# Rotation tables of a state-space layer from sines instead of a ladder of powers, and the C and B tables moved from GpSimd to VectorE

## The chip, the cores and the metric

The kernel runs on all 8 cores of one Trainium2 chip, in fp32. Each core makes 64 of the 512 rows of the output, and much that all rows need is computed by every core. The time is that of the slowest core, in microseconds (us). Engines: PE is TensorE, DVE is VectorE, ACT is ScalarE, POOL is GpSimd, SP issues most DMAs.

## The reference

One layer over x (512 x 1024) with 256 context tokens before it:

```
mod  = silu(c) @ w_mod + b_mod                       # 6 x 1024, also for c_ctx
h    = modulate(rmsnorm(x), ...)                     # also of the context
cq, ckv, kr, u, gl = split(h @ w_in)
a    = attention(q(cq), k(ckv, kr), v(ckv)) @ w_o     # 8 heads, QK norm, rotary
lam_bar = exp(lam * dt);  b_bar = (lam_bar - 1) / lam * b
xs   = scan x_t = lam_bar x_(t-1) + b_bar u_t         # complex, forward and backward
s    = glu(gelu(Re(c xs) + d u) @ w_glu)
x    = x + g1 * ((sig(ga) a + sig(gs) s) @ w_out);  x = x + g2 * conv_ffn(...)
```

## The kernel before

**Stages, in PE's order.** The modulation's first third (`mod1`, 8 panels); h transposed; ckv and kr of all tokens; six tiles of u; cq, ukv (12 half tiles), uq, 8 gate panels; q and k transposed; attention, head by head; then the state space in NB = 4 blocks of 8 groups; wo, glu, wout, then the gated MLP. The last two thirds of the modulation (`mod2`, 16 panels) are DVE's: it multiplies each panel with a spread row, 2 instructions a panel. Weights come as 1 MB panels through a ring of slots of 8 KB a partition, filled by SP in the order of `STREAM`; a load waits until the panel before it in its slot was read.

**The state space.** The scan runs over chunks of 8 tokens, NK = 96 chunks in both directions. Each chunk step is a complex rotation times a real decay, so the kernel turns the inputs by the tables E (cosine and sine of 8 theta times the chunk's number; `EE[0]` for blocks 0 and 1, `EE[1]` for blocks 2 and 3, each 2 x 1536 values a partition), runs a real scan, and turns back. For each block there are a table BP (b_bar times powers of lam_bar; four times three products of 512 values) and a table CP (c times powers; two times six products of 576 values). They depend on weights alone, and are made wherever an engine has time.

**Who makes them before.** POOL raises 8 theta to powers 1, 2, 4 ... 64 (`cmul`, in `zp`) from 20 us on, and DVE doubles `EE[0]` level by level behind it (`e_level`, 42 products). DVE makes BP of blocks 0 and 1 between the `mod2` panels, BP of 2 after the u tiles, CP of 1 between the ukv tiles (one product a tile) and CP of 0 after the keys are normalised. POOL makes, after it has scaled and turned q, in this order: `e_table(1)`, `cp_table(2)`, `cp_table(3)`, `bp_table(3)`. It starts them when DVE's CP tables are done.

**The order around attention.** DVE's queue is: for each ukv tile a sum of squares; q's norm (`qst_ready`, on which POOL's q work waits); the keys' norm and turn (`k_ready`); CP of 0; the copies of q (`qT`) and of each head's keys (`kT`) from PSUM. PE transposes the keys of head h only after those of head h-2 were copied by ACT and DVE, and the scores wait for all. An engine's queue is served in order, so whatever DVE still has ahead of `qT` holds back PE.

**The block loop.** In block b DVE turns the products of PE (four instructions on PSUM), then `turn_outputs(b-1)`, `chunk_kernels(b+1)` (in block 0 both 0 and 1), two adds, two scans, eight small products and four adds into SBD (`state_ready`). PE's order in it is u of block b+1, `kernels_of_chunks(b+1)`, `outputs(b-1)`, BP of b+1, products of b+1; the loads of the late weights wait behind the fourth `chunk_kernels`.

Of the kernel before, what the change touches and what calls it, by code (L numbers as in the profile page):

```python
# [211 lines left out]
def build(nc, a, out):  # L212
    ctx = ExitStack()
    with ctx:
# [333 lines left out]
        def _(pool):  # L548
# [25 lines left out]
            c1, s1 = tmp[13], tmp[14]  # L574

            def cmul(o_, x_, y_, t, level=None):
                ch(tt(o_[0], x_[0], y_[0], ALU.mult))
# [4 lines left out]
                if level is None:
                    ch(tt(o_[0], o_[0], t[0], ALU.subtract))
                    ch(tt(o_[1], o_[1], t[1], ALU.add))
                    ch.wait()
                else:
                    tt(o_[0], o_[0], t[0], ALU.subtract).then_inc(zp_ready, 1)
                    tt(o_[1], o_[1], t[1], ALU.add).then_inc(zp_ready, 1)
                    pool.wait_ge(zp_ready, 2 * level + 2)


            tm = (tmp[15], tmp[16])
            cmul((tmp[18], tmp[19]), (c1, s1), (c1, s1), tm)
            cmul((tmp[20], tmp[21]), (tmp[18], tmp[19]), (tmp[18], tmp[19]), tm)
            z = lambda i: (zp[:, i, 0, :], zp[:, i, 1, :])
            by_block = lambda v: v.rearrange("p (b d m) -> p d b m", b=NB, d=2)
            by_way = lambda v: v.rearrange("p (d b m) -> p d b m", b=NB, d=2)
            z8 = tuple(by_way(v) for v in (tmp[20], tmp[21]))
            cmul(tuple(by_block(v) for v in z(0)), z8, z8, tuple(by_way(v) for v in tm), level=0)
            for i in range(6):  # L600
                cmul(z(i + 1), z(i), z(i), tm, level=i + 1)
# [1457 lines left out]
```

## Time and profile before

| | |
|---|---|
| median of 3 runs | 437.55 us (437.03 to 439.36) |
| the profiled execution | 438.46 us, of which the span of its slowest core, core 5, is 436.6 us |
| spans of the 8 cores | 427.3 to 436.6 us |
| busy share of the span | PE 85%, DVE 71%, ACT 39%, POOL 25% |

A row of the timeline gives the start of an instruction or of a run of like ones, their time, and in brackets how long the engine was idle before and what released it. "Granted clock" is TensorE's, as a share of 2.4 GHz. All rows are of core 5, and times count from the start of its span.

### The profile page before, as it was taken

How to read it: one execution, taken by the hardware profiler on the slowest of the kernel's cores; microseconds unless marked ns; L12 is line 12 of the kernel's file. 1: busy time of each engine (PE TensorE's matmuls, PEld its weight loads, DVE VectorE, ACT ScalarE, POOL GpSimd, SP SyncE). 2: the span in 40 equal slices, each digit the busy share in tenths (PEclk: the TensorE clock that was granted, in tenths of full speed). 3: DMA queues.
4: the chain of work that ended last, by engine and by line, in shares of the span. 5: the costliest groups of instructions: out<-in, count | busy, mean ns of one | idle time of the engine just before them, and what ended most of it. 6: DMA issues, size and time to landing. Idle time of an engine off the chain costs nothing.

```text
span 436.6 us, 6787 instructions; the slowest of 8 cores (427.3 to 436.6 us)
## 1 busy us (share of the span) xinstructions
PE 371.3 (85%) x2491; PEld 244.3 (56%) x2491; DVE 309.0 (71%) x724; ACT 168.8 (39%) x378; POOL 110.0 (25%) x164
## 2 busy tenths in 40 slices
PE   5058799999979999989878664699897999999995
PEld 1036477544444456656667453544365788888731
DVE  6779299999986679957479898983226466666411
ACT  3566130330014541175678130213133656666310
POOL 1199000000000033089999994001000000000000
PEclk9999689999999999999999695889998999999999
DMA  7999999677886384240013350499999999999300
GB/s 214 314 357 286 343 351 287 239 233 238 276 263 205 120 299 183 95 124 23 2 26 79 115 157 2 137 321 330 349 338 341 340 339 333 336 339 352 158 2 24
DMA packets 22836, 96.81 MB, mean 222 GB/s; under 512 B 3569, under 2 KB 9553, under 8 KB 12820
## 3 DMA queue, kind: packets, MB, share of 16 engines
q1 hardware_dynamic: 21860, 94.68, 66.0%
q10 hardware_dynamic: 944, 1.70, 1.0%
q8 instruction: 20, 0.33, 0.4%
q14 instruction: 12, 0.10, 0.1%
HBM read 94.05 MB, written 2.33 MB: 221 GB/s over the span
## 4 chain that ended last, share of the span: by engine, by line
PE 55%; DVE 25%; SPq 7%; DMA 7%; issue 4%; ACT 2%; DVEq 0%; ACTq 0%
PE ps L1582 37%; DVE ring L1171 8%; DMA ring<-in_panels 7%; SPq L496 6%; PE ps L1970 4%; PE ps L1810 3%; DVE BP L1065 2%; PE ps L1760 2%; DVE W L1462 2%; DVE SBD L1065 2%; PE ps L1951 2%; DVE W L1065 2%; PE ps L1751 1%; DVE tmpA L1065 1%; DVE btmp L1065 1%
## 5 line engine op out<-in xcount | busy, mean ns | idle before, releaser
L1073 DVE SCALAR_TENSOR_TENSOR cv<-ps,VEC,cv 128x64 f32<-128x64 f32 x88 | 23.0, 282 | 32.4 <-ACT cv L1036 30.8
L1582 PE MATMUL ps<-ring,h2T 128*67 128x256 f32 x176 | 42.4, 384 | 0.3 <-DVE ring_lo L475 0.3
L1582 PE MATMUL ps<-ring,xnT 128*128 128x512 f32 x96 | 41.5, 592 | 0.0
L1171 DVE SCALAR_TENSOR_TENSOR ring<-ring,c_row 128x1024 f32<-128x1024 f32 x32 | 38.8, 1224 | 1.2 <-DMA ring<-in_panels 0.3
L1582 PE MATMUL ps<-ring,hoT 128*66 128x256 f32 (+1 forms) x160 | 33.4, 369 | 2.0 <-DMA ring<-in_panels 2.0
L1582 PE MATMUL ps<-up_hi,h2T_hi 128*67 128x256 f32 x88 | 29.0, 330 | 2.9 <-DVE ring_lo L475 2.9
L559 POOL TENSOR_TENSOR qsb<-qsb,qst 66x768 f32<-66x768 f32 x1 | 1.5, 1466 | 116.5 <-DVE qst L1073 116.5
L1582 PEld LDWEIGHTS ps<-ring,xnT 128*128 128x128 f32 x96 | 18.2, 190 | 22.1 <-issue 22.0
L1582 PEld LDWEIGHTS ps<-ring,hoT 128*66 128x66 f32 x160 | 21.9, 138 | 14.0 <-issue 3.2
L1582 PEld LDWEIGHTS ps<-ring,h2T 128*67 128x67 f32 x176 | 23.3, 142 | 11.0 <-issue 0.6
L1810 PE MATMUL ps<-CP,SBD 128*10 128x128 f32 x256 | 13.6, 382 | 17.6 <-DVE SBD L1065 17.6
L475 DVE TENSOR_TENSOR ring_lo<-ring,up_hi 128x1024 fp32r<-128x1024 f32 x22 | 26.7, 1219 | 0.0
L1680 PE MATMUL ps<-kvw,xnT 128*128 128x288 f32 x96 | 25.0, 425 | 1.6 <-DVE xnT L1070 1.6
L1624 PE MATMUL ps<-ring,cs 128*32 128x256 f32 x128 | 11.2, 478 | 17.0 <-DMA ring<-in_panels 16.2
L1582 PE MATMUL ps<-ring_lo,h2T_hi 128*67 128x256 f32 x88 | 25.0, 284 | 0.0
L1582 PE MATMUL ps<-up_hi,h2T_lo 128*67 128x256 f32 x88 | 25.0, 284 | 0.0
L1027 ACT ACTIVATE Usb<-ps,row_scale 67x256 f32<-67x256 f32 x22 | 10.4, 471 | 36.0 <-PE ps L1582 36.0
L1680 PEld LDWEIGHTS ps<-kvw,xnT 128*128 128x128 f32 x96 | 19.1, 201 | 7.1 <-issue 1.6
L469 ACT ACTIVATE up_hi<-ring 128x1024 fp32r<-128x1024 f32 x22 | 23.1, 1049 | 0.0
L1582 PE MATMUL ps<-ring,ckv 128*128 128x512 f32 x48 | 21.1, 595 | 1.3 <-DMA ring<-in_panels 1.3
L1810 PEld LDWEIGHTS ps<-CP,SBD 128*10 128x10 f32 x256 | 8.9, 125 | 21.3 <-DVE SBD L1065 19.2
L1970 PE MATMUL ps<-ring,actT 128*64 128x512 f32 x88 | 19.3, 594 | 0.0
(280 smaller groups left out, 818.3 us busy)
## 6 DMA issues: line engine op xcount, KB each, us to landing
ring<-in_panels SPq DMA_DIRECT2D x78, 1024.0 KB, 17.6
xall<-in_x SPq DMA_DIRECT2D x1, 2048.0 KB, 13.5
TTm<-kf_scratch SPq DMA_DIRECT2D x32, 64.0 KB, 2.7
u_scratch<-ust ACTq DMA_DIRECT2D x6, 256.0 KB, 6.3
ring<-in_panels SPq DMA_DIRECT2D x2, 768.0 KB, 11.5
ustage<-u_scratch SPq DMA_DIRECT2D x8, 192.0 KB, 3.5
ring<-in_panels SPq DMA_DIRECT2D x2, 576.0 KB, 16.7
xall<-in_ctx SPq DMA_DIRECT2D x1, 1024.0 KB, 17.8
```

Source lines behind the costliest of these rows:

```text
L469: act.activation(up_hi[f % 4][:, :], ring[SLOT[n]][:, PW // 2:], ACT.Copy).then_inc(up_hi_ready, 1)
L475: dve.tensor_tensor(ring_lo[SLOT[n]][:, PW // 2:], ring[SLOT[n]][:, PW // 2:], up_hi[f % 4][:, :].bitcast(F32), ALU.subtract).then_inc(up_ ...
L496: sp.dma_start(ring[SLOT[n]][:, 0:w], a["panels"][n][:, 0:w]).then_inc(raw_in[SLOT[n]], 16)
L1027: act.activation(Usb[f % 3][:, :], own_bank("up", f)[0:ROWS + 1, 0:256], ACT.Identity, scale=row_scale[:, 0:1]).then_inc(up_read, 1)
L1065: return V_.tensor_tensor(o_, x_, y_, op)
L1073: return V_.scalar_tensor_tensor(out=o_, in0=x_, scalar=s, in1=y_, op0=op0, op1=op1)
L1171: ins = V_.scalar_tensor_tensor(out=w[:, i, :] if last else vjunk[:, :], in0=w[:, i, :], scalar=1.0, in1=c_[:, :], op0=ALU.mult, op1=ALU.m ...
L1582: ins = pe.matmul(out_, w_, x_, start=(first and i == 0), stop=(last and i == len(wx) - 1))
L1624: ins = pe.matmul(bank[6 + p % 2][g:g + 32, 0:256], cs[:, k, :], w[:, k, :], start=k < 4, stop=k >= 4)
L1680: ins = pe.matmul(bank[t][:, 0:KVL + ROPE], xnT[:, k, P * t:P * t + P], kvw[:, k, :], start=k == 0, stop=k == KD - 1)
L1810: pe.matmul(bank[Y_BANK[b]][32 * m:32 * m + WIN, P * g2:P * g2 + P], SBD[r][:, d, m, g2, :], CP_[b][:, r, d, m, GC * (1 - d):GC * (1 - d) ...
L1970: ins = pe.matmul(bank[4][OWN * half:OWN * half + OWN, :], actT[:, k, :], w[:, kk, 512 * half:512 * half + 512], start=k == 0, stop=k == K ...
```

## The change

- E is computed directly. DVE reduces 8 theta to turns (8 small instructions after `lam_ready`), and `rotation_angles(h)` makes, in three instructions over 1536 values, number times turns less the nearest whole number. ACT makes the sines of it and of its half, and squares and scales for the cosine (`rotation_sines`, `rotation_cosines`): for h = 0 after h's last step, for h = 1 around gate tiles 6 and 7. The ladder (`cmul`, `zp`, `e_level`, `e_table`) is gone from POOL and DVE.
- b's load is issued ahead of the fourth `mod1` panel instead of after the eighth. BB and BP of block 0 go ahead of the wait for `mod1`, BP of block 1 between four `mod2` panels, and the other `mod2` panels follow one another.
- CP: two products a ukv tile instead of one (block 1, then block 0), and CP of block 2 on DVE after `rotation_angles(1)`, ahead of `qT`. The sums of q's squares move behind those of the keys; `sqq` has two buffers, and `qsb` another place.
- POOL has left: the ratio for b_bar, the copy of kr, q, then CP and BP of block 3, which wait for the last gate panels.

The diff, cut:

```diff
--- before.py
+++ after.py
-        zp = at("zp", 76.25, [P, 7, 2, 32])
+        turns8, index = at("turns8", 76.25, [P, 32]), at("index", 76.375, [P, NK])
...
-        qsb = at("qsb", 40, [ROWS, H, QK])
-        sqq = at("sqq", 43, [ROWS, QL])
+        qsb = at("qsb", 154, [ROWS, H, QK])
+        sqq = [at(f"sqq{i}", 43 + 1.5 * i, [ROWS, QL]) for i in range(2)]
...
-                if n == N_OF["mod2"][0]:
+                if n == N_OF["mod1"][3]:
                     sp.dma_start(Bld[:, :, :, :], a["b"]).then_inc(b_in, 16)
...
-            c1, s1 = tmp[13], tmp[14]
-
-            def cmul(o_, x_, y_, t, level=None):
-                ch(tt(o_[0], x_[0], y_[0], ALU.mult))
-                ch(tt(t[0], x_[1], y_[1], ALU.mult))
-                ch(tt(o_[1], x_[1], y_[0], ALU.mult))
-                ch(tt(t[1], x_[0], y_[1], ALU.mult))
...
-            tt(qi, qi, den, ALU.mult).then_inc(zp_ready, 1)
+            tt(qr, qr, den, ALU.mult).then_inc(ratio_ready, 1)
+            tt(qi, qi, den, ALU.mult).then_inc(ratio_ready, 1)
...
             tt(r1, tq[:, 0], tq[:, 1], ALU.subtract).then_inc(q_ready, 1)
             tt(r2, tq[:, 2], tq[:, 3], ALU.add).then_inc(q_ready, 1)
-            pool.wait_ge(cpD_ready, 2)
-            used(pool, last_of(RING_MID, N_LATE))
-            used(pool, last_of(RING_MID + 1, N_LATE))
-            e_table(1)
-            pool.wait_ge(q_T, 2)
-            cp_table(2)
-
             used(pool, last_of(0, N_LATE))
             used(pool, last_of(1, N_LATE))
             cp_table(3)
...
+            def rotation_sines(h):
+
+                act.wait_ge(angle_ready, h + 1)
+                re, im = EE[h][:, :, 0], EE[h][:, :, 1]
+                ch.step(act.activation(im, re, ACT.Sin, scale=-2 * 3.1415925))
+                ch.step(act.activation(re, re, ACT.Sin, scale=-3.1415925))
+
+            def rotation_cosines(h, step):
+
+                re = EE[h][:, :, 0]
+                if step == 0:
+                    ch.step(act.activation(re, re, ACT.Square))
+                else:
+                    act.activation(re, re, ACT.Identity, scale=-2.0, bias=1.0).then_inc(e_ready, 1)
+
+            rotation_sines(0)
+            rotation_cosines(0, 0)
+            rotation_cosines(0, 1)
...
-                if p == 1:
-                    act.wait_ge(sq_used, UKV_TILES + 1)
-                act.activation(sqq[:, :], own_bank("uq", p)[0:ROWS, 0:384], ACT.Square).then_inc(uq_sq, 1)
+                act.activation(sqq[p][:, :], own_bank("uq", p)[0:ROWS, 0:384], ACT.Square).then_inc(uq_sq, 1)
...
             for p in range(8):
+                if p == 6:
+                    rotation_sines(1)
                 gate_tile(p)
+                if p >= 6:
+                    rotation_cosines(1, p - 6)
             for h in range(H):
                 act.wait_ge(k_T, 2 * h + 1)
...
-                    act.wait_ge(e_ready, 1)
-                    act.wait_ge(eD_ready, 1)
+                    act.wait_ge(e_ready, 2)
...
+            a8, n8 = tmp[33], tmp[34]
+            ch.step(ts(a8, th, 8.0))
+            ch.step(ts(n8, a8, 0.15915494309189535, 12582912.0, ALU.mult, ALU.add))
+            ch.step(ts(n8, n8, -12582912.0, None, ALU.add))
+            ch.step(stt_(a8, n8, -6.28125, a8, ALU.mult, ALU.add))
+            ch.step(stt_(a8, n8, -0.0019350051879882812, a8, ALU.mult, ALU.add))
+            ch.step(stt_(a8, n8, -3.0199159819567e-07, a8, ALU.mult, ALU.add))
+            ch(ts(turns8[:, :].rearrange("p (b d m) -> p d b m", b=NB, d=2), a8.rearrange("p (d b m) -> p d b m", b=NB, d=2), 0.15915494309189535))
+            ch.step(V_.tensor_tensor_scan(index[:, :], ones[:, 0:NK], ones[:, 0:NK], -1.0, ALU.mult, ALU.add))
+
+            def rotation_angles(h):
+
+                re, im = EE[h][:, :, 0], EE[h][:, :, 1]
+                sh = [P, 2, 8, NK]
+                turns = turns8[:, 16 * h:16 * h + 16].rearrange("p (b x) -> p b x", b=2)[:, :, :, None]
+                ch.step(tt(re, index[:, None, None, :].to_broadcast(sh), turns.to_broadcast(sh), ALU.mult))
+                ch.step(ts(im, re, 12582912.0, None, ALU.add))
+                stt_(re, im, -12582912.0, re, ALU.add, ALU.subtract).then_inc(angle_ready, 1)
+
             def mod_panel(stage, p, cols, rows, used_, halves=(0, 1)):
...
-            E = EE[0]
-            ch(V_.memset(E[:, :, 0, :, 0:1], 1.0))
-            ch.step(V_.memset(E[:, :, 1, :, 0:1], 0.0))
-
-            def e_level(i):
-
-                V_.wait_ge(zp_ready, 2 * i + 2)
-                at_ = 1 << i
-                n = min(at_, NK - at_)
...
-                ch.step(tt(t1, e[0][:, :, :, old], zi, ALU.mult))
-                ins = tt(e[1][:, :, :, new], e[1][:, :, :, new], t1, ALU.add)
-                if at_ + n == NK:
-                    ins.then_inc(eD_ready, 1)
+            rotation_angles(0)
+            V_.wait_ge(b_in, 16)
+            V_.wait_ge(ratio_ready, 2)
+            sh = [P, NP, GC]
+            for d in range(2):
+                re_, im_ = BB[:, 0, d], BB[:, 1, d]
+                q0, q1 = (dm(tmp[25 + i])[:, d, :, None].to_broadcast(sh) for i in range(2))
+                ch(tt(re_, Bld[:, 0], q0, ALU.mult))
+                ch(tt(bbt[:, 0], Bld[:, 1], q1, ALU.mult))
+                ch(tt(im_, Bld[:, 1], q0, ALU.mult))
+                ch(tt(bbt[:, 1], Bld[:, 0], q1, ALU.mult))
+                ch.wait()
+                ch(tt(re_, re_, bbt[:, 0], ALU.subtract))
+                ch.step(stt_(im_, im_, -1.0, bbt[:, 1], ALU.mult, ALU.subtract))
+
+            def bp_half(b, d, r):
...
-            for i in range(7):
-                e_level(i)
+            for d in range(2):
+                for r in range(2):
+                    bp_half(0, d, r)
...
-            for q in range(3):
+            for q in range(16):
...
-                if q == 8:
+                if 2 <= q < 6:
+                    bp_half(1, q // 2 - 1, q % 2)
+                if q == 12:
                     V_.wait_ge(sq_lat, NT)
...
                 ins = tt(out_, x_, y_, op)
                 if d == 1 and i == 5:
                     ins.then_inc(cpD_ready, 1)
+                    V_.wait_ge(cpD_ready, (2, 1, 3)[b])
                 else:
                     ch(ins)
...
                     V_.wait_ge(k_read, UKV_TILES)
                 V_.tensor_reduce(stq[:, 0, t // 2, 4 * (t % 2):4 * (t % 2) + 4], sqt[t % 2][:, :].rearrange("p (h d) -> p h d", h=4),
                                  AX.X, ALU.add).then_inc(sq_used, 1)
-                ch.wait()
-                cp_part(1, t)
+                if t == UKV_TILES // 2:
+                    for i in range(3):
+                        V_.wait_ge(u_out[i], 16 * (NT // 3))
+                for i in (2 * t, 2 * t + 1):
+                    ch.wait()
+                    cp_part(1 if i < 12 else 0, i % 12)
                 if t == 6:
                     V_.wait_ge(cq_T, 1)
                     tt(cqT[:, :, :], bank[4][:, 0:3 * ROWS].rearrange("p (k t) -> p k t", k=3),
                        VEC[:, V_QAG:V_QAG + 3, None].to_broadcast([P, 3, ROWS]), ALU.mult).then_inc(cqT_ready, 1)
-
-
-            for p in range(2):
-                V_.wait_ge(uq_sq, p + 1)
-                V_.tensor_reduce(own_st[:, 8 + 4 * p:12 + 4 * p], sqq[:, :].rearrange("p (h d) -> p h d", h=4),
-                                 AX.X, ALU.add).then_inc(sq_used, 1)
-            V_.wait_ge(sq_used, UKV_TILES + 2)
-            ch.step(ts(own_st[:, 8:16], own_st[:, 8:16], 1.0 / QK, EPS))
-            rsqrt(qst[:, 0, :], own_st[:, 8:16], qst[:, 1, :], last=qst_ready)
...
+            for p in range(2):
+                V_.wait_ge(uq_sq, p + 1)
+                V_.tensor_reduce(own_st[:, 8 + 4 * p:12 + 4 * p], sqq[p][:, :].rearrange("p (h d) -> p h d", h=4),
+                                 AX.X, ALU.add).then_inc(sq_used, 1)
+            V_.wait_ge(sq_used, UKV_TILES + 2)
+            ch.step(ts(own_st[:, 8:16], own_st[:, 8:16], 1.0 / QK, EPS))
+            rsqrt(qst[:, 0, :], own_st[:, 8:16], qst[:, 1, :], last=qst_ready)
...
-            for i in range(3):
-                V_.wait_ge(u_out[i], 16 * (NT // 3))
-            for i in range(UKV_TILES):
-                cp_part(0, i)
+            used(V_, last_of(RING_MID, N_LATE))
+            used(V_, last_of(RING_MID + 1, N_LATE))
+            rotation_angles(1)
+            for i in range(12):
                 ch.wait()
+                cp_part(2, i)
...
-                if b >= 2:
-                    V_.wait_ge(e_ready, 1)
+                V_.wait_ge(e_ready, b // 2 + 1)
...
-                if b < 2:
-                    pe.wait_ge(cpD_ready, 2 - b)
+                if b < NB - 1:
+                    pe.wait_ge(cpD_ready, (2, 2, 3)[b])
                 else:
-                    pe.wait_ge(cp_ready, 2 * b - 2)
+                    pe.wait_ge(cp_ready, 2)
...
```

## Rows read from the trace of the kernel before

**Rows 1.** windows: stretch, us, POOL busy (count), PE's granted clock, DMA

```profile
220.10:244.30 24.20, 23.42 (x17) 0.96 0.34 93
...
267.70:280.90 13.20, 0.00 (x0) 0.76 0.19 46
```

**Rows 2.** timeline of DVE: start us, us, instruction, [idle <- releaser]

```profile
53.47 0.19 DVE L1065 TENSOR_TENSOR modb<-ps,VEC 128x32 f32<-128x32 f32 x1 [7.51 <-PE ps L1630]
```

**Rows 3.** page, groups of instructions, and GB/s of 40 slices

```profile
GB/s 214 314 357 286 343 351 287 239 233 238 276 263 205 120 299 183 95 124 23 2 26 79 115 157 2 137 321 330 349 338 341 340 339 333 336 339 352 158 2 24
...
L1171 DVE SCALAR_TENSOR_TENSOR ring<-ring,c_row 128x1024 f32<-128x1024 f32 x32 | 38.8, 1224 | 1.2 <-DMA ring<-in_panels 0.3
```

**Rows 4.** timeline of PE, 45 to 191 us

```profile
48.85 1.93 PE L1624 MATMUL ps<-ring,cs 128*32 128x256 f32 x16 [2.05 <-DMA ring<-in_panels]
...
88.04 34.50 PE L1582 MATMUL ps<-ring,xnT 128*128 128x512 f32 x80
124.52 5.58 PE L1582 MATMUL ps<-ring,hoT 128*66 128x192 f32 x32 [1.99 <-DMA ring<-in_panels]
131.43 12.28 PE L1582 MATMUL ps<-ring,ckv 128*128 128x512 f32 x28 [1.33 <-DMA ring<-in_panels]
...
156.24 27.79 PE L1582 MATMUL ps<-ring,hoT 128*66 128x256 f32 x128
...
190.75 2.77 PE L1760 MATMUL ps<-kT,qT 96*66 96x384 f32 x8 [0.60 <-DVE kT L1375]
```

**Rows 5.** timeline of DVE, 134 to 184 us

```profile
134.00 0.42 DVE L1314 TENSOR_REDUCE stq<-sqt 128x4 f32<-128x256 f32 x1 [0.53 <-ACT sqt L843]
...
159.60 0.36 DVE L1065 TENSOR_TENSOR krg<-kr 128x192 f32<-128x192 f32 x1
...
168.46 0.36 DVE L1065 TENSOR_TENSOR krg<-kr,qkg 128x192 f32<-128x192 f32 x1
...
173.31 1.75 DVE L1065 TENSOR_TENSOR ksb<-krg,stq 128x1536 f32<-128x1536 f32 x1
175.16 0.76 DVE L1065 TENSOR_TENSOR CP<-CT,LP 128x576 f32<-128x576 f32 x1
...
183.88 0.76 DVE L1065 TENSOR_TENSOR CP<-CP,dtmp 128x576 f32<-128x576 f32 x1
```

**Rows 6.** windows, 156 to 184 us: busy of PE, PEld, DVE, ACT, POOL

```profile
156.00:184.00 28.00, 28.00 (x133) 17.84 (x132) 25.57 (x50) 4.81 (x10) 7.06 (x9) 1.00 0.57 219
```

**Rows 7.** timeline of DVE in blocks 0 to 2

```profile
226.21 2.15 DVE L1065 TENSOR_TENSOR W<-W,tmpB 128x768 f32<-128x768 f32 x1
228.39 5.29 DVE L1462 TENSOR_TENSOR_SCAN W<-decay,W 128x768 f32<-128x768 f32 x2
...
272.26 0.45 DVE L1415 STREAM_TRANSPOSE yturn<-ps 128x256 f32<-128x256 f32 x1 [0.99 <-PE ps L1814]
...
275.32 3.41 DVE L1462 TENSOR_TENSOR_SCAN W<-decay,W 128x768 f32<-128x768 f32 x2
```

**Rows 8.** timeline of POOL, its tables

```profile
211.12 1.22 POOL L623 TENSOR_TENSOR CP<-CT,LP 128x576 f32<-128x576 f32 x1
...
229.40 2.67 POOL L623 TENSOR_TENSOR pt<-CT,LP 128x576 f32<-128x576 f32 x1
```

**Rows 9.** timeline of PE in blocks 0 and 3

```profile
236.98 2.46 PE L1582 MATMUL ps<-CP,bbd 128*32 128x128 f32 x32
...
244.32 1.90 PE L1810 MATMUL ps<-CP,SBD 128*10 128x128 f32 x32 [4.88 <-DVE SBD L1065]
...
293.32 1.06 PE L1810 MATMUL ps<-CP,SBD 128*10 128x128 f32 x32
```

**Rows 10.** windows of PE: busy, granted clock, DMA, GB/s

```profile
244.00:245.00 1.00, 0.68 (x16) 0.50 0.53 221
...
250.00:251.00 1.00, 1.00 (x13) 1.00 0.00 0
```

**Rows 11.** timeline of ACT, the load of a table

```profile
157.32 1.28 ACT L858 ACT_TABLE_LOAD   x1
```

More of the change, by code:

```diff
@@ L573, in _ @@
             lre, lim = (VEC[:, V_LAM:V_LAM + 64].rearrange("p (d r m) -> p r d m", d=2, r=2)[:, r] for r in range(2))
-            c1, s1 = tmp[13], tmp[14]
-            def cmul(o_, x_, y_, t, level=None):
-                ch(tt(o_[0], x_[0], y_[0], ALU.mult))
-                ch(tt(t[0], x_[1], y_[1], ALU.mult))
-                ch(tt(o_[1], x_[1], y_[0], ALU.mult))
-                ch(tt(t[1], x_[0], y_[1], ALU.mult))
-                ch.wait()
[L582 to L601, printed above, removed]
             nr, _, den, qr, qi = tmp[22:27]
@@ L670, in cp_table @@
                     pool.tensor_tensor(im, im, t1, ALU.add).then_inc(cp_ready, 1)
-                    pool.wait_ge(cp_ready, 2 * (b - 2) + d + 1)
-            def e_table(h):
-                E = EE[h]
-                ch(pool.memset(E[:, :, 0, :, 0:1], 1.0))
-                ch(pool.memset(E[:, :, 1, :, 0:1], 0.0))
-                ch.wait()
-                at_, i = 1, 0
-                e = [E[:, :, r] for r in range(2)]
-                while at_ < NK:
-                    n = min(at_, NK - at_)
-                    z = [zp[:, i, r, 16 * h:16 * h + 16].rearrange("p (b x) -> p b x", b=2)[:, :, :, None] for r in range(2)]
-                    sh = [P, 2, 8, n]
-                    t1 = pt1[:, 0:16 * n].rearrange("p (b x k) -> p b x k", b=2, x=8)
-                    new = slice(at_, at_ + n)
-                    mul(e[0][:, :, :, new], e[0][:, :, :, 0:n], z[0], sh)
-                    mul(t1, e[1][:, :, :, 0:n], z[1], sh)
-                    ch.wait()
-                    ch(pool.tensor_tensor(e[0][:, :, :, new], e[0][:, :, :, new], t1, ALU.subtract))
-                    ch.wait()
-                    mul(e[1][:, :, :, new], e[1][:, :, :, 0:n], z[0], sh)
-                    mul(t1, e[0][:, :, :, 0:n], z[1], sh)
-                    ch.wait()
-                    at_ += n
-                    i += 1
-                    ins = pool.tensor_tensor(e[1][:, :, :, new], e[1][:, :, :, new], t1, ALU.add)
-                    if at_ < NK:
-                        ch.step(ins)
-                ins.then_inc(e_ready, 1)
-                pool.wait_ge(e_ready, 1)
+                    pool.wait_ge(cp_ready, d + 1)
             shq, shr = [ROWS, H, QK], [ROWS, H, ROPE // 2]
@@ new lines, in bp_half @@
+            def bp_half(b, d, r):
+                pr, sh = slice(PB * b, PB * b + PB), [P, PB, 8, GC]
+                br, bi = (BB[:, s, d, pr, None, :].to_broadcast(sh) for s in range(2))
+                turns = [LP[:, s, 0:9, :].rearrange("p q (d m) -> p d m q", d=2)[:, d, pr, :] for s in range(2)]
+                lr, li = ((v[:, :, 0:8] if d == 0 else v[:, :, ::-1][:, :, 1:9])[:, :, :, None].to_broadcast(sh) for v in turns)
+                o_ = BP_[b][:, r, d].rearrange("p m (q c) -> p m q c", c=GC)
+                t1 = btmp[:, 0:512].rearrange("p (m q c) -> p m q c", m=PB, c=GC)
+                ch(tt(o_, bi if r else br, lr, ALU.mult))
+                ch.step(tt(t1, br if r else bi, li, ALU.mult))
+                ins = tt(o_, o_, t1, ALU.subtract if r else ALU.add)
+                if r:
+                    ins.then_inc(bpD_ready, 1)
+                    V_.wait_ge(bpD_ready, 2 * b + d + 1)
@@ L1272, in _ @@
                     V_.wait_ge(rl_ready, 1)
-            for q in range(11, 16):
-                mod2_panel(q)
             V_.wait_ge(mod2_used, 16)
```

47 lines of the change are left out of this document (2 added, 45 removed).

## Prediction

> **What bounds the kernel now.** I read the chain that ended last first: it runs through PE's products up to attention, through DVE in the block loop, and through PE again to the end. So I cut the span there. The windows of POOL [rows 1] show what stands out: block 0 takes 24.2 us, block 2 takes 13.2 us for much the same work, and POOL is busy in the one and idle in the other (block 1 is like block 0). The timelines of DVE and POOL show how [rows 7, 8]: an add of 768 values takes 2.15 us and two scans 5.29 us (3.41 in block 2), while a POOL product that takes 1.22 us alone takes 2.67 us. Laid side by side, DVE and POOL take strict turns. Before that, PE is the bound: one run of u tiles to 122.5 us, with waits for panels of 1.99 and 1.33 us behind it, then ukv, uq and gates to 184.0 us [rows 4]. DVE has slack ahead of mod1, 7.51 us idle [rows 2], and little between 156 and 184 us, 25.6 of 28 us busy [rows 6].
>
> **The start.** DVE's 42 products of the ladder end at 53.47 - 7.51 = 46.0 us. In their place from 29 us: angles(0), three instructions over 1536 values; one with two SBUF inputs takes 1.75 us [rows 5], the constant one is taken at 1.0 (no row; at most 1.75), so 4.5 us. BB and BP of block 0 follow: 12 products of 256 values and 12 of 512, some 4.5 and 8.2 us by their size. They end near 46 us too and lie under the same wait. The turns fit into DVE's idle time at 20 to 24 us. What costs is b's load, 0.25 MB put ahead of five mod1 panels: PE waits for the last of them at 48.85 us [rows 4], and at 340 GB/s [rows 3] it comes 0.75 us later. I count +0.75; 0 if that stretch of the queue has room. ACT's sines for E0 fall into its idle stretch ahead of the first ckv tile: free, unless they took longer than PE's ckv products.
>
> **mod2.** A panel costs DVE 2 x 1.22 = 2.5 us [rows 3], but 4.5 us with a BP part, and that held the loads to about 236 GB/s in slices 8 to 10 [rows 3]. Now four BP parts stand there instead of eight, and no BB: 12.5 us less, and a panel comes every 3.1 us at 340 GB/s. PE's u tiles hide all of that; what reaches the path is that cq and ukv are there in time: 1.99 + 1.33 us. PE ends the gates at 184.03 + 0.75 - 3.32 = 181.5 us. If the loads are held up elsewhere, 184.8.
>
> **DVE up to the tables of block 2.** This is the part that decides. From the end of the u tiles to the first sum of squares DVE needs 134.00 - 0.53 - 122.54 = 10.9 us (BP of 2, cq's norm) [rows 4, 5], unchanged: 123.3 + 10.9 = 134.2 us. A ukv tile now is a sum (0.34 start to start) and two products (0.79 and 0.66): 1.79 us, more than PE's four products of 0.44 at 131.43 us [rows 4], 1.75, so DVE sets the pace: 12 x 1.79 + 0.3 = 21.8, to 155.9 us. PE has four banks of slack and is not held. The keys' sums took 8.9 us from 159.60 to 168.46 [rows 5] beside POOL's 7.1 us of q work [rows 6]; they are 17 short instructions of 0.24, 4.1 us without POOL, which is idle now: 160.0. Then q's sums and norm, 3.2 us: 163.2. Now POOL starts on q, and beside it DVE has the keys' scaling, 6.7 us alone from 168.46 to 175.16 [rows 5]. Taking turns costs between the 4.8 us it cost before and POOL's whole 7.1; I take 5.4: keys ready at 175.2, as before. angles(1), 4.5 us: 179.7.
>
> CP of block 2 is 12 products of 0.79 us from 175.16 to 183.88 [rows 5], 9.5 us if nothing disturbs. But POOL's CP of 3 waits for the last gate panel, 181.5 us, and starts there: 2.2 products are done, 9.8 are not. The price of a turn: in rows 7, from 226.21 to 233.68, DVE's 4.2 us of work (0.87 and the scans' 3.4) took 7.5 us over three POOL instructions, 1.1 us each. So 9.8 x (0.67 + 1.1) = 17.3 us, and DVE comes to `qT` at 198.8 us. Bounds: 189.2 with no turns at all, 202.5 if all twelve are contested. The Trainium skill, page "SBUF — State Buffer", section "Who interferes with whom", says that a DVE instruction with two SBUF inputs and a GpSimd one that reads SBUF exclude each other, and that the second fully blocks until the first ends. By that, with POOL's mean of 1.28, the end would be 200.6 instead of 198.8; I keep the measured turn.
>
> **What waits for it.** `qT`, and behind it `kT`: PE can transpose only the first two heads. Before, the scores began at 190.75 us [rows 4]. Now: 198.8 + 0.7 (qT) + 0.4 (first keys); six heads remain. PE was idle for 16 us by then, and its clock falls in such gaps: after 4.88 us idle the products at 244.32 run at 0.50, 1.2 GHz, and 1.00, 2.4 GHz, is back by 250 us [rows 9, 10]. A head takes (190.75 - 0.60 - 184.03)/8 = 0.76 us at full clock [rows 4]; with 5.5 us at half clock the six take 7.1. With the last copy the scores begin at 207.4 us, +16.65. At full clock it would be 2.6 less. ACT meanwhile waits at gate 6 for the angles (179.7), then sines, square and scaling, 1.5 us each (estimate from its rate on the other tiles), and two table loads of 1.28 [rows 11]: `kT` from 187.7 us, hidden behind DVE. Queued behind that wait are gates 6 and 7 and the copies; nobody needs them sooner. By the Trainium skill, page "ScalarE: Activation LUTs", section "What ACT_TABLE_LOAD costs", a switch is 2.66 us with its drain: ACT would be ready at 190.4, still hidden here, but in the first rival below it would be last by 1 us.
>
> **The block loop.** POOL's 30 us of tables end before block 0. DVE's block 0 is then 13.3 us of work, so PE binds: `kernels_of_chunks(2)` ends at 239.44 [rows 9]; `outputs(0)`, until now waiting for SBD until 244.32, follows at once and at full clock (32 products in 1.06 us, not 1.90 [rows 9]), 2.4 us: 241.9. From `turn_outputs` to the end of a block DVE needs 280.9 - 272.3 = 8.6 us [rows 1, 7]: 250.5. Block 2's four instructions on PSUM take 3.6 us (267.7 to 272.26 less 0.99), and outputs(1) run beside them: 254.1, and with 8.6 us block 2 ends at 262.7 to 263 instead of 280.9. Block 3 and all behind it keep their length: -17.9 us. With the outputs at half clock, each 2 us longer, -14. The late loads wait for the fourth chunk_kernels, which moves by as much.
>
> **Sum.** 438.46 + 16.65 - 17.9 = 437.2 us for the profiled execution. It is 0.9 us above the median of the runs, so 436.3 us. The gain of the loop is real and large; the late q and keys give it back.
>
> **Rivals.** (1) DVE is earlier, or POOL later, and few products are contested. For: each us that DVE gains before 181.5 takes 2.2 us off the end (1 + 1.1/0.79), and some 50 short instructions are estimates. Against: the ukv tiles leave DVE no slack. At 176 us instead of 179.7 the sum is 428; with no contest it is 427. (2) The turns don't come with these operands. Against: rows 7 and 8 are such operands. Also 427. (3) Slower: POOL's q work costs the keys' scaling all its 7.1 us, and DVE starts CP of 2 after 181.5, where all twelve are contested: 202.5 instead of 198.8, 440 us. It decides from 1.8 us of delay on. (4) The outputs in the loop stay at half clock: 440 us. That E by sines changes nothing of itself holds in all of them; it only takes work off POOL.
>
> **How the numbers follow.** Forecast 0.36, (1) 0.25, (2) 0.08, (3) 0.18, (4) 0.13. The likeliest gives 436.3 us; its own range is 433 to 440. To hold 8 in 10, with the bounds of 189 and 202.5 for `qT`: 428 to 443. A measurement of this kernel tells 0.5%, 435.4 to 439.7 us, from no change. Faster: (1), (2) and 0.06 of the forecast, 0.39. Slower: 0.8 of (3) and (4) and 0.03, 0.28. The same: 0.33.
>
> **What would show it.** DVE's copies `qT` near 199 us and PE idle for 16 us ahead of them; CP products of DVE at 1.8 us start to start from 181 us on, beside POOL's; blocks 0 to 2 each near 13 us with POOL idle; no wait for a panel before cq. It is wrong if DVE's CP products stay at 0.79 us, if POOL starts later than the last gate, or if PE and not DVE is late at the scores.

## The result, and the profile after

The changed kernel takes 435.47 us (median of 9 runs), the kernel before 437.55 (9 runs on the same chip). The ratio is 0.9947, with a 95% interval of 0.9924 to 0.9971: 1.3 to 3.3 us less. The interval lies on both sides of the 0.5% that a measurement of this kernel can tell, so the gain is at the edge of what is shown. The forecast was 436.3 us. The experiments e1 to e4 ran on a chip where the kernel before took 435.83 us. In e5 to e12 most cores, those of the kernel before too (452 to 453 us), had a granted clock of 0.90 to 0.92 instead of 0.96, so those times are read only as a ratio to the kernel before on the same chip.

The profiled execution took 434.32 us, its slowest core 432.5 (before 436.6), clock 0.96. First the page: the head, the busy time of each engine, and the clock line, 10.8 us to a digit. POOL is busy for half of what it was, PE's time has hardly moved, and the clock has a new dip at slices 18 and 19.

```profile
span 432.5 us, 6662 instructions; the slowest of 8 cores (429.8 to 432.5 us)
...
PE 366.1 (85%) x2491; PEld 243.1 (56%) x2491; DVE 298.7 (69%) x706; ACT 182.3 (42%) x388; POOL 55.1 (13%) x54
...
PEclk9999879999999999956999999899996999999999
```

Then the stretch that decides, on DVE: the keys' scaling, the angles of E(1), CP of 2, and the copies of queries and keys.

```profile
168.42 3.52 DVE L1017 TENSOR_TENSOR ksb<-ksb,stq 128x3072 f32<-128x3072 f32 x1
...
173.96 1.84 DVE L1017 TENSOR_TENSOR E<-index,turns 128x1536 f32<-128x1536 f32 x1
...
176.97 1.89 DVE L1025 SCALAR_TENSOR_TENSOR E<-E 128x1536 f32<-128x1536 f32 x1
178.78 0.74 DVE L1017 TENSOR_TENSOR CP<-CT,LP 128x576 f32<-128x576 f32 x1
...
180.35 0.76 DVE L1017 TENSOR_TENSOR CP<-CP,dtmp 128x576 f32<-128x576 f32 x1
181.15 1.67 DVE L1017 TENSOR_TENSOR CP<-CT,LP 128x576 f32<-128x576 f32 x1
182.84 1.65 DVE L1017 TENSOR_TENSOR dtmp<-CT,LP 128x576 f32<-128x576 f32 x1
...
195.02 1.83 DVE L1017 TENSOR_TENSOR CP<-CP,dtmp 128x576 f32<-128x576 f32 x1
196.89 0.77 DVE L1323 COPY qT<-ps 96x264 f32<-96x264 f32 x2
```

Twelve products of one kind: the first three start 0.79 us apart and last 0.76; from 181.15 on they start 1.69, 1.69 and 1.88 us apart. That is what is called turns here: a product of one engine lasts longer while the other's is at work. The same moment on POOL, and the tail of its tables:

```profile
174.27 2.98 POOL L559 TENSOR_TENSOR qsb<-tq 66x128 f32<-66x128 f32 x2
180.55 1.64 POOL L593 TENSOR_TENSOR CP<-CT,LP 128x576 f32<-128x576 f32 x1 [3.31 <-PE ps L1532]
...
185.83 1.61 POOL L593 TENSOR_TENSOR CP<-CT,LP 128x576 f32<-128x576 f32 x1
...
213.65 1.26 POOL L620 TENSOR_TENSOR BP<-BP,pt 128x512 f32<-128x512 f32 x1
```

POOL's CP of 3 begins at 180.55, when the last gate's products end, and three of its products take 5.28 us, 180.55 to 185.83. Its tables are done at 214.9, 19 us ahead of block 0. The queries' work ahead of them took it 14.1 us, 163.13 to 177.2. On PE, what waits for `qT` and `kT`:

```profile
180.77 1.47 PE L1701 MATMUL ps<-ident,ksb 128*96 128x128 f32 x12
198.14 6.05 PE L1701 MATMUL ps<-ident,ksb 128*96 128x128 f32 x36 [15.89 <-DVE kT L1326]
204.79 2.77 PE L1710 MATMUL ps<-kT,qT 96*66 96x384 f32 x8 [0.60 <-DVE kT L1326]
```

PE is idle for 15.89 us and makes 36 transposes in 6.05; the scores begin 14.0 us later than in [rows 4]. From there to the first `W` of block 0 both kernels need 29.4 us. The block loop on DVE, the first `W` of each block and the two scans:

```profile
234.23 0.96 DVE L1017 TENSOR_TENSOR W<-ps,E 128x768 f32<-128x768 f32 x1 [4.50 <-PE ps L1819]
...
241.01 3.41 DVE L1412 TENSOR_TENSOR_SCAN W<-decay,W 128x768 f32<-128x768 f32 x2
...
248.85 0.96 DVE L1017 TENSOR_TENSOR W<-ps,E 128x768 f32<-128x768 f32 x1 [1.50 <-PE ps L1819]
...
255.71 0.45 DVE L1366 STREAM_TRANSPOSE yturn<-ps 128x256 f32<-128x256 f32 x1 [3.30 <-PE ps L1764]
...
264.29 0.96 DVE L1017 TENSOR_TENSOR W<-ps,E 128x768 f32<-128x768 f32 x1
...
276.32 0.96 DVE L1017 TENSOR_TENSOR W<-ps,E 128x768 f32<-128x768 f32 x1
```

The scans take 3.41 us in every block, where they took 5.29 in block 0 [rows 7]. Blocks 0 to 2 take 14.6, 15.4 and 12.0 us, 42.1 together; before they took 60.7 (first `W` at 220.12, block 3's at 280.85). With block 3 (11.7 us, 12.3 before) the loop is 53.8 us instead of 73.0. On the span that is +14.1 at block 0, -19.2 in the loop, +1.0 behind it (144.5 us, 143.5 before): -4.1.

These are the slowest cores, core 5 before and core 6 after, and core 5 is no typical one. The same points on all eight cores of the two profiled executions:

| us | before, range | before, median | after, range | after, median |
|---|---|---|---|---|
| end of the gates on PE | 177.4 to 184.0 | 180.0 | 178.9 to 181.7 | 180.8 |
| scores begin | 184.1 to 190.8 | 186.7 | 203.7 to 206.3 | 205.2 |
| length of the block loop | 71.6 to 73.0 | 72.3 | 53.4 to 53.8 | 53.6 |
| from the loop to the end | 141.6 to 143.5 | 142.4 | 142.8 to 144.5 | 143.1 |
| span | 427.3 to 436.6 | 430.6 | 429.8 to 432.5 | 431.6 |

Before, three cores wait 3.1 to 3.8 us for panels ahead of the gates (core 5: 1.99 + 1.33) and the others 0 to 1.2; after, none waits there. So in these two executions the slowest core is 4.1 us shorter and the median core 1.0 us longer: it loses 18.5 us at the scores and gains 18.6 in the loop.

### The profile page after: what moved, and what is told of

Read it like the earlier page. It is cut to its first block, busy times and chain, and to the rows that moved or that the text cites. A ratio compares the mean times of both kernels' runs of the same rounds, so it can differ in the third digit from the quotient of the medians.

```text
span 432.5 us, 6662 instructions; the slowest of 8 cores (429.8 to 432.5 us)
## 1 busy us (share of the span) xinstructions
PE 366.1 (85%) x2491; PEld 243.1 (56%) x2491; DVE 298.7 (69%) x706; ACT 182.3 (42%) x388; POOL 55.1 (13%) x54
## 4 chain that ended last, share of the span: by engine, by line
PE 41%; DVE 12%; ACT 3%; issue 3%; DVEq 0%; ACTq 0%
PE ps L1532 24%; PE ps L1920 4%; DVE CP L1017 3%; PE ps L1710 2%; PE ps L1901 2%; PE ps L1760 2%; PE ps L1701 1%; DVE dtmp L1017 1%; PE ps L1819 1%; DVE W L1412 1%; DVE W L1017 1%; PE ps L1846 1%; PE ps L1719 1%; PE ps L1779 1%; PE ps L1805 1%
## 5 line engine op out<-in xcount | busy, mean ns | idle before, releaser
L1532 PE MATMUL ps<-ring,h2T 128*67 128x256 f32 x176 | 43.4, 391 | 0.3 <-DVE ring_lo L475 0.3
L1532 PE MATMUL ps<-up_hi,h2T_hi 128*67 128x256 f32 x88 | 29.4, 334 | 2.9 <-DVE ring_lo L475 2.9
L1574 PE MATMUL ps<-ring,cs 128*32 128x256 f32 x128 | 10.3, 447 | 18.9 <-DMA ring<-in_panels 18.1
L1630 PEld LDWEIGHTS ps<-kvw,xnT 128*128 128x128 f32 x96 | 19.2, 201 | 7.2 <-issue 1.7
L1701 PE MATMUL ps<-ident,ksb 128*96 128x128 f32 x48 | 7.5, 327 | 15.9 <-DVE kT L1326 15.9
L1574 PEld LDWEIGHTS ps<-ring,cs 128*32 128x32 f32 x128 | 3.8, 121 | 23.6 <-DMA ring<-in_panels 20.7
```

The source lines that it names most:

```text
L1532: ins = pe.matmul(out_, w_, x_, start=(first and i == 0), stop=(last and i == len(wx) - 1))
L1574: ins = pe.matmul(bank[6 + p % 2][g:g + 32, 0:256], cs[:, k, :], w[:, k, :], start=k < 4, stop=k >= 4)
L1630: ins = pe.matmul(bank[t][:, 0:KVL + ROPE], xnT[:, k, P * t:P * t + P], kvw[:, k, :], start=k == 0, stop=k == KD - 1)
L1701: ins = pe.transpose(bank[2 * (h % 2) + t // 4][0:QK, P * (t % 4):P * (t % 4) + P], ksb[:, t, h, :], ident[:, :])
```

## The experiments

Theory A: DVE's CP of 2 and POOL's CP of 3 take turns, and this sits ahead of the scores, where it gives back most of what the loop gains. Rivals: the products are slow by their place (B), the turns would only move elsewhere (C), the loop's gain is the clock's or has another source (D), the keys' transposes lose to a cold clock (E) or are paced by copies (F), DVE's work in the loop takes no turns with POOL (G), POOL's early products delay the keys (H).

**e1: POOL's tables wait.**

```
+            pool.wait_ge(qT_ready, 1)
             cp_table(3)
```

> The changed kernel with one wait more: POOL begins its tables of block 3 only when DVE has copied the queries (qT_ready), so behind DVE's twelve CP products of block 2. Theory A (those products are slow because POOL's take turns with them): they run at 0.79 us each from 178.8 us, qT comes at 188.3 instead of 196.9, the scores begin at about 196.2, POOL's tables run from 189 to about 219 beside attention, whose DVE work reads PSUM, and end ahead of block 0 at 225.6. The end comes 8.6 us sooner: about 427 us, 0.976 of the kernel before. Rival B (the products are slow for themselves, by their place or operands): nothing moves, 435.5 us. Rival C (the turns only move, from these products into attention and block 0): scores at 196, but attention or block 0 longer by some 5 us, about 431 us.

425.55 us, 0.9771 (0.9733 to 0.9809). DVE first, then PE, in its timelines:

```profile
178.38 0.74 DVE L1018 TENSOR_TENSOR CP<-CT,LP 128x576 f32<-128x576 f32 x1
...
187.09 0.76 DVE L1018 TENSOR_TENSOR CP<-CP,dtmp 128x576 f32<-128x576 f32 x1
187.88 0.77 DVE L1324 COPY qT<-ps 96x264 f32<-96x264 f32 x2
...
226.02 0.96 DVE L1018 TENSOR_TENSOR W<-ps,E 128x768 f32<-128x768 f32 x1 [4.51 <-PE ps L1820]
```

```profile
189.13 6.82 PE L1702 MATMUL ps<-ident,ksb 128*96 128x128 f32 x36 [6.41 <-DVE kT L1327]
196.55 2.77 PE L1711 MATMUL ps<-kT,qT 96*66 96x384 f32 x8 [0.60 <-DVE kT L1327]
```

All twelve products start 0.79 us apart (187.09 - 178.38 over 11), `qT` comes at 187.88, the scores begin at 196.55, block 0 at 226.02, all within 0.5 us of theory A. POOL's three products of a part, 5.28 us in the changed kernel (180.55 to 185.83), take 3.94 here (188.49 to 192.43). From the scores to block 0 it is 29.5 us and block 0 takes 14.6, as in the changed kernel: B and C fall. One wait is worth 1.8% (0.9771 against 0.9947).

**e2: CP of 2 on POOL again**, behind the queries' transposes and ahead of CP of 3, E still by sines.

```
-            for i in range(12):
-                ch.wait()
-                cp_part(2, i)
...
+            pool.wait_ge(q_T, 2)
+            cp_table(2)
             used(pool, last_of(0, N_LATE))
```

> The changed kernel with one part of the change undone: CP of block 2 is made by POOL again, ahead of its tables of block 3 and behind the queries' transposes; E still comes from sines, everything else of the change stays. Theory A: DVE is free at 178.9 us and copies queries and keys at once; ACT's sines, which wait for the angles, then set the keys' copies (its first at 186.7 us), the scores begin near 192.5 us, 12 us sooner than in the changed kernel. POOL needs 12 + 12 products of about 1.3 us and 12 of 1.15, 45 us from 180.7, to about 226, and so three or four of them fall into block 0 at 222, for about 3 us. The end comes 9 us sooner: about 426.5 us. Rival B (the loop is short only while POOL has none of the tables of block 2 to make, whatever the time): the loop grows back towards 73 us and the end comes later than 435. Rival C (what is late at the scores is the sines and their table loads, not the products): scores not before 200 us, about 431 us.

423.56 us, 0.9725 (0.9685 to 0.9764). ACT, PE and DVE of its slowest core:

```profile
174.32 1.28 ACT L743 ACT_TABLE_LOAD   x1
179.22 1.48 ACT L743 ACTIVATE E<-E 128x1536 f32<-128x1536 f32 x1 [3.62 <-DVE E L1027]
...
182.24 1.28 ACT L809 ACT_TABLE_LOAD   x1
183.54 0.38 ACT L809 ACTIVATE gates<-ps 66x256 f32<-66x256 f32 x1
...
186.97 1.06 ACT L819 ACTIVATE kT<-ps 96x512 f32<-96x512 f32 x2
```

```profile
187.61 6.94 PE L1699 MATMUL ps<-ident,ksb 128*96 128x128 f32 x36 [5.04 <-ACT kT L819]
195.15 2.77 PE L1708 MATMUL ps<-kT,qT 96*66 96x384 f32 x8 [0.60 <-DVE kT L1324]
```

```profile
224.60 0.96 DVE L1019 TENSOR_TENSOR W<-ps,E 128x768 f32<-128x768 f32 x1 [4.50 <-PE ps L1817]
```

```profile
224.75 1.10 POOL L593 TENSOR_TENSOR pt<-BB,LP 128x512 f32<-128x512 f32 x1
```

```profile
188.00:193.00 5.00, 5.00 (x26) 4.78 (x25) 1.26 (x3) 2.24 (x5) 4.84 (x4) 0.50 0.00 0
```

`qT` is copied at 181.06. Now ACT is last: its sines wait for the angles, two loads of a table lie around them, and its first keys' copy starts at 186.97. After 5.04 us of idle time PE's transposes run at 0.50, 1.2 GHz (the last row: 188 to 193 us, PE busy in all of it), at 1.28 us a head, and the scores begin at 195.15, 2.6 us behind the forecast of 192.5. The loop made that good: POOL's last two products (224.75 to 227.2 us) fall into block 0, but DVE's first products of `W`, which read PSUM and one tile of SBUF, keep their 0.96 us beside them. Block 0 takes the same 14.6 us, not 3 more. The Trainium skill, page "SBUF — State Buffer", section "Who interferes with whom", says that a DVE instruction with at most one SBUF input, outside its two-port modes, does not contend with GpSimd; these rows agree. B (that the loop grows back) and C (scores not before 200 us) fall. Block 2's C table on POOL costs the loop nothing: it is done at 197.1 us, and what it pushes back, BP of block 3, ends 2.6 us into block 0, before DVE comes to its additions over SBUF (229.53). The intervals of e1 and e2 overlap, so which of the two is faster is not shown.

**e3: the kernel before, POOL's tables left out** (E of blocks 2 and 3, CP of 2 and 3, BP of 3 are filled with ones).

```
-            e_table(1)
+            pool.memset(EE[1][:, :, :, :, :], 1.0).then_inc(e_ready, 1)
...
-            cp_table(2)
+            pool.memset(CP_[2][:, :, :, :, :], 1.0).then_inc(cp_ready, 2)
```

> The kernel before, in which POOL leaves out its tables: E of blocks 2 and 3, CP of 2 and 3 and BP of 3 are not worked out but filled with ones by one memset each, so four short instructions stand in the place of 45 us of products. It prices what POOL's tables cost the block loop alone. Theory A (all of the loop's gain is turns with POOL): scores at 190.7 us as before, blocks 0, 1 and 2 at 14.6, 15.4 and 12.0 us as in the changed kernel, loop 54 us instead of 73, profiled execution about 419 us. Rival D (the outputs' products at half clock, or work that DVE no longer has in it, make a part of the gain): the loop stays above 58 us, 423 us or more.

418.82 us (one execution, span 417.0). DVE's first `W` of blocks 0 and 1, the scans, and the last instructions of block 3:

```profile
219.31 0.96 DVE L1069 TENSOR_TENSOR W<-ps,E 128x768 f32<-128x768 f32 x1 [4.43 <-PE ps L1873]
...
226.17 3.41 DVE L1466 TENSOR_TENSOR_SCAN W<-decay,W 128x768 f32<-128x768 f32 x2
...
233.98 0.96 DVE L1069 TENSOR_TENSOR W<-ps,E 128x768 f32<-128x768 f32 x1 [1.46 <-PE ps L1873]
...
272.68 1.04 DVE L1069 TENSOR_TENSOR SBD<-tmpA,tmpB 64x80 f32<-64x80 f32 x4
```

and PE's transposes of the keys, all eight heads without a gap:

```profile
183.53 5.80 PE L1755 MATMUL ps<-ident,ksb 128*96 128x128 f32 x48
```

Blocks 0 to 2 take 14.7, 15.5 and 12.0 us, and the loop from 219.31 to 273.7 is 54.4 us instead of 73.0. So 18.6 of the 19.2 us come from POOL's tables alone, and D falls. The mean clock of the loop rose with it, from 0.84 to 0.94: PE no longer waits for DVE ahead of the outputs of blocks 0 and 1, and their slow clock was a consequence of that wait. Those of block 2 still follow 4.29 us of idle time, at 0.50 (261 to 266 us).

**e4: PE kept at work in the wait.**

```
+                if h == 2:
+                    pe.wait_ge(gate_read, 8)
+                    for _ in range(56):
+                        pe.transpose(bank[6][:, 0:P], ident[:, :], ident[:, :])
```

> The changed kernel in which PE, while it waits for the keys' copies, makes 56 transposes of the identity into a bank that nobody reads, from ACT's last read of the gates at 185.1 us on; they end at about 196 us, ahead of DVE's first copy at 197.6. They only keep the engine at work. Theory E (the 16 us of idle time cost clock, and that cost stands on the path): the last six heads' 36 transposes take 4.7 us instead of 6.05 and the scores begin 1.5 to 2 us sooner, 433.7 us. Rival F (the copies of ACT and DVE set the pace of the heads at either clock): nothing moves, 435.5 us.

435.24 us, 0.9981 (0.9958 to 1.0003). It told nothing apart, since the filling ended early:

```profile
186.79 7.94 PE L1700 MATMUL ps<-ident 128*128 128x128 f32 x56 [3.18 <-ACT gates L807]
199.54 6.30 PE L1705 MATMUL ps<-ident,ksb 128*96 128x128 f32 x36 [4.80 <-DVE kT L1326]
```

4.80 us of idle time were left, the clock from 199 to 203 us was 0.50, and the 36 transposes took 6.30 us.

**e5, e10: the same with 86 transposes.**

> As the run before with PE's transposes of the identity, which ended 4.8 us ahead of the keys and left the clock as low as without them; now 86 instead of 56 of them, 0.142 us each, so that they end at about 199 us and leave no gap. Theory E (the clock is lost in the gap and costs 2 us on the path): PE's granted clock stays high through the keys' transposes, the six heads' 36 transposes take 4.7 us and not 6.05, and the scores begin 6.0 us behind DVE's last wait for them instead of 7.4: 434 us, 0.991 to 0.992 of the kernel before. Rival F (the copies set the pace): a head stays at 1.28 us for the first three, 435.5 us.

> The same kernel as e5_pe_busy_to_the_end, at the clock of the other runs. Theory E: six heads' transposes in 4.7 to 4.9 us, scores about 6.0 us behind the first key copy instead of 7.4, 434 us, 0.991 to 0.993 of the kernel before. Rival F: 435.5 us.

e5 gives no ratio (454.4 us at the least, the kernel before 452.5 in the median); e10 gave 1.0026 (0.9985 to 1.0067). Both ran at the lower clock, where the gates end 26 to 27 us later (206.4 and 207.4 us). This is e10, PE, then DVE, then POOL:

```profile
209.37 11.46 PE L1700 MATMUL ps<-ident 128*128 128x128 f32 x86
220.66 4.90 PE L1705 MATMUL ps<-ident,ksb 128*96 128x128 f32 x36
```

```profile
194.83 0.74 DVE L1017 TENSOR_TENSOR CP<-CT,LP 128x576 f32<-128x576 f32 x1
...
203.53 0.76 DVE L1017 TENSOR_TENSOR CP<-CP,dtmp 128x576 f32<-128x576 f32 x1
207.80 0.77 DVE L1323 COPY qT<-ps 96x264 f32<-96x264 f32 x2 [3.51 <-PE ps L1692]
```

```profile
207.51 1.23 POOL L593 TENSOR_TENSOR CP<-CT,LP 128x576 f32<-128x576 f32 x1 [14.22 <-PE ps L1532]
```

The queries and keys were ready, and the filling itself (11.46 us) stood on the path; the times say nothing on E. Two things can be read all the same. Without a gap 36 transposes take 4.90 us, at a granted clock of 0.81 in that stretch, so the copies themselves allow a head every 0.8 us and F falls. And with PE late, CP of 2 is over at 204.3, ahead of POOL's start at 207.51: all twelve products at 0.79 us, and DVE waits for PE. The same products in the same order have no turns when POOL starts 3 us behind the last of them.

**e11: e2 with 24 such transposes**, from ACT's read of gate 6 to its first copy of keys (e4's diff, `gate_read, 7`).

> e2_cp2_on_pool, in which PE was idle for 5.0 us ahead of the keys' transposes of the third head and then made 36 transposes in 6.94 us, five heads at 1.28 us each; now PE makes 24 transposes of the identity from ACT's read of gate 6 (183.9 us) to ACT's first copy of keys (187.5 us), which leaves 1.3 us of idle time. Theory E (the idle time costs clock and the clock costs time on the path): a head takes 0.77 us, the 36 transposes take 4.7 to 4.9 us, the scores begin at 193.0 instead of 195.2 us, 421.5 us, 0.967 to 0.968 of the kernel before. Rival F (the copies set the pace): as e2_cp2_on_pool, 0.9725.

0.9872 (0.9845 to 0.9899), at the lower clock again, with the filling (3.33 us) on the path. The heads took 4.90 us for 36 transposes, without a gap. What the clock is worth in the time of the kernel stays unshown; only its size in the transposes is read off, below.

**e6, e8: sines early.** CP of 2 on POOL, angles ahead of the keys' scaling, sines ahead of gate 5 and the cosines one gate earlier too.

```
             rsqrt(qst[:, 0, :], own_st[:, 8:16], qst[:, 1, :], last=qst_ready)
+            used(V_, last_of(RING_MID, N_LATE))
+            used(V_, last_of(RING_MID + 1, N_LATE))
+            rotation_angles(1)
...
-                if p == 6:
+                if p == 5:
                     rotation_sines(1)
```

> CP of block 2 on POOL (e2_cp2_on_pool), and DVE makes the angles of E(1) ahead of the keys' scaling instead of behind it, so that ACT takes the sines before gate 5 instead of before gate 6. There the sines held ACT until 187 us, PE waited 5.0 us for the first keys' copy and ran five heads at the low clock. Theory A: now ACT copies keys from 182 us, PE has no gap and a head takes 0.77 us, the scores begin at 187.5 us, 7.6 us sooner. POOL's 36 products still take to about 226 us, but block 0 begins at 217, so eight of them take turns with DVE's work in blocks 0 and 1, for 1.0 us each: blocks 0 and 1 together 8 us longer. The end is that of e2_cp2_on_pool or 1 us sooner: 422.5 to 424 us. Rival G (PSUM-reading work of DVE in the block loop takes no turns with POOL, or only the scans do): the end comes 5 to 8 us sooner, 416 to 419 us.

> The same kernel as e6_sines_early, whose runs all had a granted clock near 0.91 on every core, the kernel before too, so that PE came to the end of the gates 25 us later than in the other runs and hid what DVE and POOL do. At the clock of the other runs, theory A: the scores begin at 188 to 190 us, POOL's tables meet blocks 0 and 1 for some 6 to 8 us, 420 to 424 us. Rival G (DVE's work in the loop takes no turns with POOL): 416 to 418 us.

e6 took 444.44 us against 452.54 (0.982, without an interval); e8 gave 0.9787 (0.969 to 0.9883). At this clock PE hid the stretch before the scores. Of the rival G one thing can be read in e6: POOL's last three products, 249.52 to 255.8 us, fall on the additions and scans of block 0.

```profile
244.42 0.96 DVE L1019 TENSOR_TENSOR W<-ps,E 128x768 f32<-128x768 f32 x1 [4.50 <-PE ps L1817]
...
252.15 5.22 DVE L1410 TENSOR_TENSOR_SCAN W<-decay,W 128x768 f32<-128x768 f32 x2
```

The scans take 5.22 us instead of 3.41, and the addition ahead of them 1.85 instead of 0.95. Turns come in the loop where both operands are in SBUF, so G falls for all of DVE's work there; its form that only the work on PSUM takes none agrees with this and with e2. Block 0 is 15.9 us instead of 14.6.

**e7, e9, e12: and POOL begins CP of 2 at once**, `used(pool, last_of(RING_MID + 1, N_LATE))` in the place of the wait for `q_T`.

> As e6_sines_early, and POOL begins CP of block 2 as soon as it has done the queries, at about 178 us, without the wait for their transposes (181.3 us). Theory A: POOL's tables end 3.5 us sooner, at about 222.5 us, three of its products less meet the block loop, the end comes 3 us sooner than in e6_sines_early: 419.5 to 421 us. Rival G: nothing changes against e6_sines_early.

> The same kernel as e7_sines_early_pool_at_once, for the same reason. In its disturbed profile one core at full clock began its scores at 188.5 us and block 0 at 218.0 us, with POOL done at 220 us and one product of POOL in block 0. Theory A: 418 to 420 us, 0.960 to 0.964 of the kernel before, 3 us or more below e8_sines_early_again. Rival H (POOL's first products hold up the keys' scaling by as much as they save later, since then DVE and not PE is last at the queries' copy): the same as e8_sines_early_again.

> The same kernel as e7_sines_early_pool_at_once, if the chip grants its full clock this time. Theory A: scores between 188.5 and 192.9 us, as on the two cores at full clock of that profile, POOL's tables done at 220 to 224 us beside a block 0 that begins at 218 to 222 us, 418.5 to 421 us, 0.960 to 0.966 of the kernel before. Rival H (POOL's first products hold up the keys' scaling by as much as they save later): as e2_cp2_on_pool, 0.9725.

In this order 0.985 (445.71 against 452.54, without an interval), 0.9803 (0.9714 to 0.9891) and 0.9862 (0.9837 to 0.9886): at this clock not to be told from e6 and e8. In e7's profile cores 0 and 1 ran at 0.97 and 0.98, with a span of 418.0 us each (e2's cores: 418.1 to 422.1). Core 0, PE:

```profile
180.81 7.11 PE L1699 MATMUL ps<-ident,ksb 128*96 128x128 f32 x48 [4.20 <-DVE ksb L1019]
188.52 2.77 PE L1708 MATMUL ps<-kT,qT 96*66 96x384 f32 x8 [0.60 <-DVE kT L1324]
```

Here DVE is last again, and PE waits 4.20 us for it. Two things make it late. The angles, now ahead of the keys, meet POOL's work on the queries and take 8.1 us instead of 4.9 (e2), and POOL's first products of CP meet the keys' turn and scaling (4.12, 4.26 and 2.76 us instead of 3.39, 3.52 and 2.01 beside the queries in e2, 2.2 us more). The scores begin at 188.5 us on this core and at 192.9 on the other. So both A and H are at work, and two cores are too few for a size. Whether this version beats e2 at full clock stays open.

## Why the prediction was right, and where its terms were off

The time (436.3, measured 435.47) and the balance of a late `qT` against a shorter loop were right. Its terms were off by 1 to 3 us, and that the sum came within 0.8 us is in part luck, as the lines behind the list show.

- **The start.** Angles 4.5 us: measured 1.75 + 0.96 + 1.76 and the steps between, 30.33 to 34.79. BB and BP end at 47.7 us, not 46, still under the wait of 6.15 us at 53.82. PE's kv products start at 55.34 us instead of 54.99 on the slowest cores: 0.35, where 0.75 was counted.
- **mod2.** PE ends the gates at 180.5 us; forecast 181.5. No wait for cq or ukv is left. 0.4 of the extra 1.0 us is b's load. The 3.32 us saved were waits of core 5; over the eight cores the gates end at 180.0 us before and 180.8 after in the median. The term holds for the slowest core, which sets the time, and for few others.
- **ukv and the sums.** Forecast 155.9, 160.0, 163.2; measured 155.7, 159.7, 163.0.
- **Keys' scaling beside POOL's q work.** Forecast 12.1 us (6.7 and turns of 5.4), measured 10.9 (163.0 to 173.9). The turns cost DVE 4.2 us and POOL more than was looked at: its q work took 14.1 us from start to end instead of 7.3. Nothing waited for that.
- **CP of 2.** Three products free (forecast 2.2), nine at 1.75 us each (1.77). `qT` came at 196.9 instead of 198.8. DVE's start was 0.9 us early, but so was POOL's, with the gates (180.55, forecast 181.5), so DVE gained nothing on POOL and the slope of the first rival was not tested. The other 1.0 us is the third product, which ran free as a whole (0.8), and the price (0.2). The price itself was met by luck in part: its 0.67 us is in no row. With the 0.79 of [rows 5] and the 1.1 of [rows 7] a contested product would be 1.89 us and `qT` 200.0; and 1 + 1.1/0.79 is 2.4, where the prediction has 2.2.
- **The keys' transposes.** The clock did fall, and ACT was hidden by DVE, as forecast. Without a gap and at a clock of 1.00 the last 36 transposes take 5.80 - 1.47 = 4.33 us (e3; 1.47 for the first twelve, after). Here they took 6.05, not 7.1, so the gap cost 1.7 us, where 2.6 was counted: the half clock lasted to about 201.9, 3.7 us and not 5.5. In e1 it cost 2.5 (6.82) and in e2 2.6 (6.94), after shorter gaps (6.41 and 5.04 us). Those are the slowest cores; over all eight the 36 took 6.05 to 6.47 us here, 5.69 to 6.92 in e1 and 6.43 to 6.94 in e2. That it stands on the path is read from the rows alone; the three runs that were to show it in the time (e4, e10, e11) did not. The scores began at 204.8 us, +14.0 instead of +16.65.
- **The block loop.** -19.2 instead of -17.9: blocks 0 to 2 gave 18.6, and block 3, which was said to keep its length, 0.6. The outputs of blocks 0 and 1 did run at full clock (a mean of 0.97 in the loop); rival 4 did not come.
- **Behind the loop** 1.0 us was lost that no step had; its cause was not tried. The other seven cores need 142.8 to 143.3 us there, 1.2 to 1.7 less than core 6, so most of it is that core's own.

The sum on the profiled execution was -1.25 by forecast (+16.65 - 17.9) and is -4.1 on the span. The medians moved by -2.1: the profiled execution of before was 0.9 us above its median and that of after 1.2 below. So the forecast of the median came closer (0.8 us) than its terms did (2.65, 1.3 and 1.0 us, the last with the other sign): the misses partly cancel, and the 0.9 us between profiled execution and median did not carry over to the changed kernel. Rival 1 did not come because DVE gained nothing on POOL where it needed 3.7 us; rival 3 (all twelve contested) needed 1.8 us of delay against POOL. By the Trainium skill, page "ScalarE: Activation LUTs", section "What ACT_TABLE_LOAD costs", a switch of tables costs 2.66 us with its drain. The rows of e2 show 1.28 us and the next instruction 1.30 us behind the load's start (182.24, 183.54): the measurement decides, and it is half of that.

The change did two things of unlike value. E by sines took E(1) off POOL, 26.4 us of its time (184.69 to 211.12 before), and with a start 3.4 us earlier (181.34) this gets POOL done early enough (e2); nearly all of the loop's gain comes from there (e3). No run has the sines alone, so what the earlier start adds is not separated. Moving CP of 2 to DVE as well added nothing to that, since with its twelve products, 15.8 us of POOL's time, POOL still ends before it costs block 0 anything; it put them on the path, nine of them at 2.2 times their price. With it undone the ratio is 0.9725 instead of 0.9947.

## What to carry to other kernels

When work is moved off an engine that disturbs another, ask at which moment the two must not meet, not how much each has to do: one wait (e1) gave 1.8% by moving the same instructions 8 us. Price a product that meets the other engine's at nearly both engines' cost (here 1.75 us, where 0.79 and 1.31 alone add up to 2.10), and put the one that nobody waits for behind the one on the path. A shorter queue on the helper is worth something only down to the point where it is done before the critical stretch begins; what is moved beyond that is paid for on the other engine. And look at all cores before a wait of the slowest one is counted as a gain: it can be that core's own.
